# Layer step of an RG-LRU, pooling and MLP block on eight cores: the front rebuilt around 512 columns a core

### Which function is being tuned?

```python
h = rmsnorm(x, norm_mix_g)
u_x, u_gate, u_pool = split(h @ w_in)                 # 2048 -> 3 x 1024
xc, new_conv = causal_conv(u_x, conv_buf, conv_w, conv_b)          # width 4, depthwise
r = sigmoid(xc @ w_a + b_a); i = sigmoid(xc @ w_x + b_x)           # per head of 128, 8 heads
a = exp(-8 * r * softplus(-lam)); mult = sqrt(1 - a * a)           # mult = 1 at position 0
hs = scan(h[t] = a[t] * h[t-1] + xc * i * mult)                    # over all positions
y_lru = hs * gelu(u_gate)
y_pool = (window_means(u_pool) - u_pool) @ w_pool * scale          # windows 2, 4, 8, 16
x = x + concat(y_lru, y_pool) @ w_out
x = x + relu(rmsnorm(x, norm_mlp_g) @ w_up) ** 2 @ w_down          # 2048 -> 8192 -> 2048
y = rmsnorm(x, norm_final_g)
```

### What does the change do?

Each core now works on exactly 512 columns; the new tokens are dealt so that core 7 has none, core 6 has two and the others one, and starts of sequences are handled by small flag columns on VectorE in place of masks. The scan's input is one matmul of 512 columns per term. The gate products are plain fp32 with unsplit weights that are loaded once (1 MiB), two matmuls a head in place of twelve. The decay is computed with one step fewer, and GpSimd's five products a head are gone: what is left of them is on VectorE. GpSimd's three weight splits go back to VectorE. The pool branch is projected before the gate branch, and the output projection begins with the pool's half. The low part of a unit is written over its raw slot; there are 10 slots, and a slot is loaded again once TensorE has used the unit. The first unit comes in four parts. The up and down projections and the end of the kernel are as before, but for the slots.

```diff
-COLS = PROMPT + OLD + 1
-HALF = COLS // 2
-OWN_AT = PROMPT - OWN
-SAMPLE = COLS - 1
-H0_AT = SAMPLE - 1
-T = COLS - OWN_AT
+COLS = PROMPT
+CELL = 64
+OWN_AT = COLS - CELL - 1
+T = 68
+TURN_AT = COLS - T
 HALO_AT = OWN_AT - POOL_BUF
 GROWS = COLS - HALO_AT
-PROWS = GROWS + POOL_BUF
+SAMPLES = 2
+PROWS = GROWS + SAMPLES * POOL_BUF
 EXT = OLD + COLS
+LEAD = 2
+FLAGGED = COLS // CELL + 1
+FLAGS = FLAGGED * 3
 BANK = 512
 UNIT = 4 * BANK
 X_PER = 4
-RAW_COLS = X_PER * COLS
 X_UNITS = KC // X_PER
 ROW_TILES = [(r, min(P, HALO_AT - r)) for r in range(0, HALO_AT, P)] + [(HALO_AT, GROWS)]
-def whole_rows(rows):
-    return rows // 16 * 16
-RESTS = [t for t, (_, rows) in enumerate(ROW_TILES) if rows > whole_rows(rows)]
-RAW, SLOTS = 7, 3
+RAW, SLOTS = 10, 3
...
-_fill = [("ga", k) for k in range(GK)] + [("po", k) for k in range(GK)]
-def _fills(n):
-    return [_fill.pop(0) for _ in range(n)]
-BETWEEN = {}
-def _gates(m, before=0):
-    units = [("rg", m)] + _fills(before + 1)
-    BETWEEN[units[-1]] = m
-    return units
-AHEAD = 3
-STREAM = [("ux", m) for m in range(AHEAD)] + _fills(4) + _gates(0)
-for _m in range(AHEAD, HEADS):
-    STREAM += [("ux", _m)] + _gates(_m - 2)
-STREAM += _gates(HEADS - 2, 2) + _gates(HEADS - 1, 2)
-assert not _fill
-WP_BEFORE = 6
-STREAM += [("out", k) for k in range(WP_BEFORE)] + [("wp", 0)] + [("out", k) for k in range(WP_BEFORE, KC)]
+STREAM = [("ux", 0), ("ux", 1), ("ux", 2), ("po", 0), ("po", 1), ("ux", 3), ("po", 2), ("po", 3), ("ux", 4),
+          ("po", 4), ("po", 5), ("ux", 5), ("po", 6), ("po", 7), ("ux", 6), ("ga", 0), ("ga", 1), ("ga", 2),
+          ("ux", 7), ("ga", 3), ("ga", 4), ("ga", 5), ("ga", 6), ("wp", 0), ("ga", 7)]
+STREAM += [("out", k) for k in (*range(HEADS, KC), *range(HEADS))]
 STREAM += [("up", b * KC + k) for b in range(BLOCKS) for k in range(KC)]
 STREAM += [("down", k) for k in range(FK)]
 INDEX = {key: w for w, key in enumerate(STREAM)}
-WIDTH = {"rg": 2 * P}
-LOADS = ([("w", 0)] + [("x", r) for r in range(X_UNITS)] + [("w", w) for w in range(1, AHEAD)]
-         + [("row", t) for t in range(len(ROW_TILES))] + [("w", w) for w in range(AHEAD, len(STREAM))])
+GATE_AT = [INDEX[key] for key in (("po", 1), ("po", 2), ("po", 4), ("po", 6), ("ga", 0), ("ga", 2), ("ga", 3), ("ga", 7))]
+UX_BANK = [0, 1, 5, 0, 1, 0, 1, 0]
+W_PARTS = 4
+FIRST_ROWS = 3
+LOADS = ([("w", 0)] + [("x", r) for r in range(X_UNITS)] + [("w", 1)] + [("row", t) for t in range(FIRST_ROWS)] + [("w", 2)]
...
+         + [("row", t) for t in range(FIRST_ROWS, len(ROW_TILES))] + [("w", w) for w in range(3, len(STREAM))])
...
-EVAC_AFTER = [NORM_AFTER + 2] + _taken
...
+SLOT = {w: w % SLOTS for w in range(len(STREAM))}
+ROWS_AFTER = {t: 1 if t < FIRST_ROWS else 2 for t in range(len(ROW_TILES))}
+NORM_AFTER = 2
+UX = [INDEX["ux", m] for m in range(HEADS)]
+EVAC_AFTER = [NORM_AFTER + 1, NORM_AFTER + 2] + [u + 3 for u in UX[2:]]
+CONV_AFTER = [NORM_AFTER + 1, NORM_AFTER + 3, UX[2] + 3] + [u + 4 for u in UX[3:]]
+GATES_AFTER = [GATE_AT[0] + 1] + [g + 2 for g in GATE_AT[1:]]
+DECAY_AFTER = [GATE_AT[0] + 2] + [g + 2 for g in GATE_AT[1:5]] + [GATE_AT[5] + 3, GATE_AT[6] + 4, GATE_AT[7] + 2]
+ROOT_AFTER = [GATE_AT[0] + 3] + [g + 4 for g in GATE_AT[1:5]] + [GATE_AT[5] + 3, GATE_AT[6] + 5, GATE_AT[7] + 3]
+SCAN_AFTER = ROOT_AFTER
+POOL_ROWS_AFTER = UX[HEADS - 1] + 3
+TURN_POOL_AT = INDEX["ga", 4]
+POOLED_AFTER = TURN_POOL_AT + 3
+Y_POOL_AFTER = INDEX["wp", 0] + 3
+GATE_ROWS_AFTER = GA_END + 3
+TURN_GATE_AT = GA_END + 4
+GELU_AFTER = GA_END + 6
+Y_LRU_AFTER = GELU_AFTER + 1
...
-        place("raw", [P, RAW, RAW_COLS])
+        place("raw", [P, RAW, UNIT])
+        place("raw_lo", [P, RAW, UNIT], F32R, 0)
         place("w_hi", [P, SLOTS, UNIT], F32R)
-        place("w_lo", [P, SLOTS, UNIT], F32R)
-        place("gate_w_hi", [P, GATE_SLOTS, 2 * P], F32R)
-        place("gate_w_lo", [P, GATE_SLOTS, 2 * P], F32R)
...
         def split_of(w):
-            if STREAM[w][0] == "rg":
-                slot = STREAM[w][1] % GATE_SLOTS
-                return b["gate_w_hi"][:, slot, :], b["gate_w_lo"][:, slot, :]
-            return w_hi[:, SLOT[w], :], w_lo[:, SLOT[w], :]
-        def low_done(w):
-            if w in POOL_LOW:
-                return pool_lo_ready, POOL_LOWS.index(w) + 1
-            return lo_ready, VECTOR_LOWS.index(w) + 1
+            return w_hi[:, SLOT[w], :], b["raw_lo"][:, LOAD_OF["w", w] % RAW, :]
...
-                        sp.wait_ge(*low_done(n))
+                        sp.wait_ge(*used(n))
...
-                for w in POOL_LOWS:
-                    if POOL_LOW[w] == m:
-                        high, low = split_of(w)
-                        pool.wait_ge(hi_ready, w + 1)
-                        pool.tensor_tensor(low, raw_of(w), high.bitcast(F32), ALU.subtract).then_inc(pool_lo_ready, 1)
-                u = xc[m % 3]
-                pool.wait_ge(xi_ready, m + 1)
-                pool.tensor_tensor(tanh_x[:], u[:], masks[:, 1, :], ALU.mult).then_inc(masked, 1)
-                pool.wait_ge(masked, 2 * m + 1)
-                pool.tensor_tensor(u[:], u[:], masks[:, 0, :], ALU.mult).then_inc(masked, 1)
-                pool.wait_ge(masked, 2 * m + 2)
-                pool.wait_ge(recip_ready, m + 1)
-                pool.tensor_tensor(u[:], u[:], q[:], ALU.mult).then_inc(scaled, 1)
...
-            def gate_product(m, g):
-                w = INDEX["rg", m]
-                wh, wl = (v.rearrange("p (g e) -> p g e", g=2) for v in split_of(w))
-                if g == 0:
-                    pe.wait_ge(hi_ready, w + 1)
-                    pe.wait_ge(*low_done(w))
-                    pe.wait_ge(xc_lo_ready, m + 1)
-                out = take_pair(("ax"[g], m))
-                terms = ((wh, xc_hi), (wh, xc_lo), (wl, xc_hi))
-                for t, (a, x) in enumerate(terms):
-                    for n in range(2):
-                        mm = pe.matmul(out[:, n, :], a[:, g, :], x[:, n * HALF:(n + 1) * HALF], start=(t == 0), stop=(t == 2))
-                mm.then_inc(gates_mm if g == 0 else gates_used, 1)
...
+            def gate_products(m):
+                pe.wait_ge(gates_in, 16)
+                pe.wait_ge(xc_ready, m + 1)
+                if m > 0:
+                    pe.wait_ge(tanh_ready, 2 * m)
+                for g in range(2):
+                    pe.matmul(ps[:, 2 + g, :], w_rg[:, m, g, :], xc[m % 3][:], start=True, stop=True).then_inc(gate_mm, 1)
...
-                        for which in range(2):
-                            pe.wait_ge(pair_left[which], 1 + max(before for p, before in PAIR.values() if p == which))
-                        pe.wait_ge(y_lo_ready, 1)
-                    if n >= PARTS[1].start:
-                        pe.wait_ge(y_lo_ready, 2 + n - PARTS[1].start)
+                    if n == HEADS:
+                        pe.wait_ge(ext_ready, HEADS)
+                        pe.wait_ge(tanh_ready, 2 * HEADS)
+                    if n >= HEADS:
+                        pe.wait_ge(y_lo_ready, n - HEADS + 1)
+                    else:
+                        pe.wait_ge(lru_lo_ready, 1)
                     y_hi, y_lo = (lru_hi, lru_lo) if n < HEADS else (pool_hi, pool_lo)
-                    stream_rows(w, y_hi[:, n % HEADS, :], y_lo[:, n % HEADS, :], 0, T, n == 0, n == KC - 1)
-                    if n == KC - 1:
+                    stream_rows(w, y_hi[:, n % HEADS, :], y_lo[:, n % HEADS, :], 0, T, n == HEADS, w == OUT_END)
...
+            def gate_tanhs(m):
                 act.wait_ge(lru_c_ready, 1)
-                if g == 0:
-                    act.wait_ge(gates_mm, m + 1)
+                for g, tile in enumerate((t_a[m % 2], t_x)):
+                    if g == 0 and m >= 2:
+                        act.wait_ge(lru_done, m - 1)
+                    if g == 1 and m >= 1:
+                        act.wait_ge(xi_ready, m)
+                    act.wait_ge(gate_mm, 2 * m + g + 1)
+                    act.activation(tile[:], ps[:, 2 + g, :], ACT.Tanh, scale=0.5,
+                                   bias=half_bias[:, g * HEADS + m:g * HEADS + m + 1]).then_inc(tanh_ready, 1)
+            def decay_activations(m):
+                t = t_a[m % 2]
+                act.wait_ge(tanh_ready, 2 * m + 1)
+                if m == 0:
+                    act.wait_ge(pads_set, 3)
                 else:
-                    act.wait_ge(*used(INDEX["rg", m]))
-                act.activation(halves(tile[:]), pair(u), ACT.Tanh, scale=0.5,
-                               bias=half_bias[:, g * HEADS + m:g * HEADS + m + 1]).then_inc(pair_left[PAIR[u][0]], 1)
-            def decay_activations(m):
-                u = ("a", m)
-                act.wait_ge(pair_left[PAIR[u][0]], PAIR[u][1] + 1)
-                act.activation(q[:], tanh_a[:], ACT.Exp, scale=lru_c[:, 1, m:m + 1],
+                    act.wait_ge(gated, m)
+                act.activation(mult, t[:], ACT.Exp, scale=lru_c[:, 1, m:m + 1],
                                bias=lru_c[:, 1, m:m + 1]).then_inc(decay_exp, 1)
```

(179 more changed lines are left out.)

441 lines of the change are left out of this document (195 added, 246 removed).

### What does the profiler show before the change?

The page is one execution under the profiler, slowest core; times in us unless marked ns, Lnnn a source line. Parts: engine busy times, 40 slices in busy tenths (PEclk is TensorE's granted clock), DMA queues, the critical chain, the costliest instruction groups (busy, mean ns, idle before and its releaser), DMA issues.

```text
span 693.6 us, 7415 instructions; the slowest of 8 cores (687.8 to 693.6 us)
## 1 busy us (share of the span) xinstructions
PE 604.6 (87%) x2954; PEld 391.4 (56%) x2954; DVE 546.7 (79%) x453; ACT 434.3 (63%) x361; POOL 124.9 (18%) x78
## 2 busy tenths in 40 slices
PE   1997958998665799899999999999999999999992
PEld 1994848987443465455565555554555455544551
DVE  5708889999999978888787887877877777777774
ACT  4656635567367656687766766766756566565662
POOL 0000424443375520000300500500400000000002
PEclk9998989999888899999999999999999999999997
DMA  8999433232575799999999999999999999999970
GB/s 248 340 265 330 149 129 116 82 113 77 194 235 181 230 194 321 338 344 348 343 325 337 349 345 343 323 339 334 346 340 341 326 343 338 346 346 330 342 234 32
DMA packets 30362, 189.64 MB, mean 273 GB/s; under 512 B 3312, under 2 KB 4624, under 8 KB 9708
## 3 DMA queue, kind: packets, MB, share of 16 engines
q1 hardware_dynamic: 29864, 187.68, 81.7%
q0 software_dynamic: 464, 1.49, 1.0%
HBM read 188.43 MB, written 0.73 MB: 273 GB/s over the span
## 4 chain that ended last, share of the span: by engine, by line
DMA 40%; DVE 27%; PE 10%; ACT 8%; issue 5%; ACTq 0%; DVEq 0%
DMA raw<-w_down 23%; DMA raw<-w_up 17%; DVE w_lo L890 13%; ACT w_hi L706 6%; PE ps L510 3%; PE ps L512 2%; PE ps L515 2%; DVE tanh_a L1028 2%; DVE xc L986 2%; DVE decay L1010 2%; DVE decay L1013 1%; DVE xc_lo L998 1%; PE ps L536 1%; DVE gate_w_lo L890 1%; DVE q L1015 1%
## 5 line engine op out<-in xcount | busy, mean ns | idle before, releaser
L890 DVE TENSOR_TENSOR w_lo<-raw,w_hi 128x2048 fp32r<-128x2048 f32 x165 | 396.8, 2415 | 99.3 <-ACT w_hi L706 98.6
L706 ACT ACTIVATE w_hi<-raw 128x2048 fp32r<-128x2048 f32 x168 | 320.8, 1916 | 145.9 <-DMA raw<-w_down 73.0
L515 PE MATMUL ps<-w_lo,f_hi 128*68 128x512 f32 x252 | 71.4, 405 | 7.4 <-DVE w_lo L890 6.3
L493 POOL TENSOR_TENSOR f_rows<-f_rows 68x512 f32<-68x512 f32 x16 | 35.8, 2266 | 208.7 <-ACT f_rows L780 208.7
L515 PE MATMUL ps<-w_lo,x_hi 128*68 128x512 f32 x256 | 70.5, 397 | 2.5 <-DVE w_lo L890 1.7
L510 PE MATMUL ps<-w_hi,x_hi 128*68 128x512 f32 x256 | 70.9, 399 | 1.3 <-ACT w_hi L706 1.3
L510 PE MATMUL ps<-w_hi,f_hi 128*68 128x512 f32 x252 | 69.4, 397 | 1.3 <-ACT w_hi L706 1.1
L512 PE MATMUL ps<-w_hi,x_lo 128*68 128x512 f32 x256 | 69.7, 394 | 0.0
L512 PE MATMUL ps<-w_hi,f_lo 128*68 128x512 f32 x252 | 68.4, 393 | 0.0
L565 PE MATMUL ps<-x_hi,w_hi 128*128 128x258 f32 x256 | 53.6, 292 | 16.0 <-DVE x_lo L1100 14.7
L515 PEld LDWEIGHTS ps<-w_lo,f_hi 128*68 128x68 f32 x252 | 30.7, 138 | 44.8 <-DVE w_lo L890 31.2
(11 more groups left out here) (171 smaller groups left out, 639.3 us busy)
## 6 DMA issues: line engine op xcount, KB each, us to landing
raw<-w_up SPq DMA_DIRECT2D x64, 1024.0 KB, 16.9
raw<-w_down SPq DMA_DIRECT2D x63, 1024.0 KB, 17.5
raw<-w_in SPq DMA_DIRECT2D x16, 1024.0 KB, 6.5
raw<-w_out SPq DMA_DIRECT2D x16, 1024.0 KB, 7.6
raw<-w_ux SPq DMA_DIRECT2D x8, 1024.0 KB, 8.1
raw<-x_cols SPq DMA_DIRECT2D x4, 1032.0 KB, 15.2
raw<-x_rows SPq DMA_DIRECT2D x3, 1024.0 KB, 21.8
raw<-w_rg SPq DMA_DIRECT2D x8, 128.0 KB, 3.8
```

Of the source, the lines that this page charges most:

```text
L493: pool.tensor_tensor(part, part, part, ALU.mult).then_inc(f_squared, 1)
L515: mm = pe.matmul(ps[0:rows, bank + c, :], high, wl[:, c * BANK:(c + 1) * BANK], start=False, stop=last)
L706: act.activation(split_of(w)[0], raw_of(w), ACT.Copy).then_inc(hi_ready, 1)
L890: dve.tensor_tensor(low, raw_of(w), high.bitcast(F32), ALU.subtract).then_inc(lo_ready, 1)
```

### How fast was the old version?

| | before |
|---|---|
| time, median of 3 (lowest, highest), us | 697.89 (693.74, 714.33) |
| the profiled execution: time, span, us | 695.42, 693.6 |
| spans of the 8 cores, us | 687.8 to 693.6 |
| TensorE matmul busy, us (share) | 604.6 (87%) |
| VectorE busy | 546.7 (79%) |
| ScalarE busy | 434.3 (63%) |
| GpSimd busy | 124.9 (18%) |
| moved by DMA, MB, mean GB/s | 189.64, 273 |

### What happened to the run time?

Faster: a run takes 6.5% less time than it did.

| | before | after |
|---|---|---|
| time, median (lowest, highest), us | 696.94 (693.74, 714.33) | 649.82 (649.2, 652.95) |
| ratio, 95% interval | | 0.9347 [0.9296, 0.9399] |
| span of the profiled execution, us | 693.6 | 647.4 |
| VectorE, ScalarE, GpSimd busy, us | 546.7, 434.3, 124.9 | 493.6, 430.4, 38.6 |
| moved by DMA, MB | 189.64 | 189.43 |

What follows compares the result with a forecast made beforehand. The weight stream was taken to bound the kernel, idling from 60 to 240 us where VectorE sets the pace. 40 to 45 us there plus 20 us for slots and order gave 698 - 65 = 633 us, range 606 to 662.

Steps and rivals of the forecast that it cites:

- the front: 60 to 240 us: the weight stream moves 158 GB/s, not 336, while VectorE, busy 167 of 180 us, sets the pace.
- The end hangs on the last weights: End of the kernel: the last wait is for w_down, landing at 672 us; the stream's tail of 22 us afterwards stays.
- VectorE's instructions get shorter once GpSimd is idle: 60 to 240 us: decay step from 1.52 to near 0.76 us, weight splits of 2.82 us each 0.4 us less.
- VectorE's work to the last scan: 60 to 240 us: VectorE keeps about 127 us of its 167, with 36 us net saved in the heads.
- TensorE does not shrink: 60 to 240 us: 512 columns cost two matmuls of 258, fp32 gates about three split products; TensorE's 142 us nearly bind.
- 20 us for ten slots and the pool's half first: Last heads: ten landing slots and the output's pool half ahead of the last scans keep the stream running, another 20 us.
- the 45 us of the front: 60 to 240 us: with work taken from VectorE, the 180 us become about 135 to 140, 40 to 45 us earlier.

### Why the prediction held, and the term of it that missed

The forecast was 633 us with a range from 606 to 662; the measured time is 649.8, and the direction was given a chance of 0.94. The main cause, stated outright: the front was paced by VectorE with GpSimd beside it, and while the front ran, the weight stream that sets the end stood half idle. With GpSimd's five products a head left out of the kernel before, and nothing else, the time fell from 702.1 to 673.7 us, 28 us where the whole change brought 46. With the fp32 gates as well it fell to 669.0. The remaining 14 us (19 if times on two chips are compared and not ratios) need the slots, the order of the stream, the columns and the shorter decay; no run here parts these four in the kernel before. Of the 28 us, the larger part is VectorE's instructions no longer waiting for GpSimd's, and not the shorter chain of each head. For the same splits and scans from 60 us to the last scan, VectorE's busy time fell from 171.9 to 132.1 us, while its idle time, all that a shorter chain can save, had been 12.9 us and rose to 21.4. The last scan came 31.3 us earlier. The count of VectorE's instructions matters less: with the gates alone in fp32, 20 us of VectorE's work were gone and the kernel gained 6 us.

*The end hangs on the last weights.* The forecast said that the stream runs at 336 GB/s to the end, that the front leaves it short, and that a tail of 22 us follows the last landing. So it is: the last scan ended 44.3 us earlier, the last landing came 46.3 us earlier (625.6 against 671.9 us), and the tail stayed at 22 us.

*VectorE's instructions get shorter once GpSimd is idle.* The decay step was expected near 0.76 us and took 0.69; a split was put at 0.4 us less and took 0.53 less. Where a single case can be followed, the loss is one whole wait, as the trace of the kernel before shows. GpSimd's and VectorE's instructions around one scan (start us, us, what):

```profile
197.47 3.22 POOL L477 TENSOR_TENSOR xc<-xc,tanh_x 128x516 f32<-128x516 f32 x1
200.63 4.78 POOL L462 TENSOR_TENSOR w_lo<-raw,w_hi 128x2048 fp32r<-128x2048 f32 x1
```

```profile
199.46 1.51 DVE L890 TENSOR_TENSOR gate_w_lo<-raw,gate_w_hi 128x256 fp32r<-128x256 f32 x1
...
201.09 5.41 DVE L1028 TENSOR_TENSOR_SCAN tanh_a<-decay,xc 128x516 f32<-128x516 f32 x1
206.54 0.20 DVE L1030 COPY h_own<-tanh_a 128x68 f32<-128x68 f32 x1
```

A scan of 1.23 us takes 5.41, because a split on GpSimd began 0.46 us ahead of it and ends at 205.41; from there to the scan's end it is 1.09 us. With GpSimd's products left out and its splits kept, the two scans that met such a split took 5.43 and 5.44 us and also ended 1.09 us after it. The split on VectorE of the small gate weights, 0.42 us without GpSimd's products, takes 1.51 and ends just after GpSimd's product did (200.69). The Trainium skill, "SBUF — State Buffer", section "SBUF: two separate sides", says that a VectorE instruction with two SBUF inputs and a GpSimd one that reads SBUF share a pair of ports under an exclusive lock, so that the later one waits for the whole of the other. The trace agrees: 5.41 us is the rest of GpSimd's 4.78 and a scan.

*VectorE's work to the last scan.* It was to fall by 40 us, from 167 to about 127. From 60 us to the last scan it fell by 55, from 171.9 to 116.9 us, so this saving was put too small.

*TensorE does not shrink.* Nearly right: a scan input of 48 matmuls of 512 columns takes 10.9 us, 0.227 us each, where two of 258 were put at 0.29; the gates in fp32 take 1.72 us a head (twelve split products, at 0.147 us, 1.76). That TensorE would then nearly bind is what the trace shows (20.0 of 20 us busy from 100 to 120 us, and no gap in the chain from 68 to 135 us), but its busy time must be read with care. With 30 us of matmuls left out of the scan's input, the round fell only from 18.1 to 15.8 us, VectorE's pace, and the kernel gained 3 us by the times and 10 by the ratios. The Trainium skill, "Perfetto Trace Analysis", section "Identifying the Most-Contended Engine", warns that the busy share of matmuls is a poor measure of how close TensorE is to its limit, since they are pipelined, and points to the weight loads' share; here the loads are busy 14.5 of the 20 us in which the matmuls show 20.0.

*The term that missed: 20 us for ten slots and the pool's half first.* It was added on top of the 45 us of the front, and on top nothing came: by the last scan 44.3 us were gained, at the last landing 46.3. The forecast had the stream run on during the last heads; from 150 to 200 us it moves 170 GB/s, hardly more than the 150 before, since a slot comes free only when TensorE has read it, and TensorE, granted 0.79 of its clock there on this core, sets the rate. The two parts do matter, but as a condition of the 45 us and not beside them: the fp32 gates and the idle GpSimd alone, with seven slots and the old order, gave 32 us, not 45. With seven slots the changed kernel took 13 us more, and with the scan's half of the output first 17 us more, as TensorE then waits 21.6 us for the scan's output (its last scan also came 15 us later, so some of that is the placing). Ten slots held until use are near the seven slots and three low parts of before, so by this reckoning most of what they are worth only pays for the longer hold; that was not measured by itself. Had this term been 2 us, the sum would have been 651.

### What carries over to other kernels?

Where a stream of weights sets the end, look for the stretch in which it is not moving, and ask which engine frees its slots there; the gain is what the last landing moves, no more. An engine that "helps" VectorE can cost it more than it takes: before counting its instructions, compare the mean of one VectorE shape with and without GpSimd running (0.69 and 1.52 us here). Parts that cover a wait (another order, deeper slots) added 2 us here on top of the faster front, yet cost 13 and 17 us when they were taken out one by one; size them by undoing them, not by adding them to the sum.

### What did the runs show of the hardware that was not expected?

Taking 23 us of instructions off VectorE alone, with GpSimd still at work, gave 6 us: GpSimd's busy time in the front rose from 79 to 93 us, and VectorE's idle time up to the last scan from 12.9 to 26.5.

In the profiled run of the changed kernel core 0 is granted 0.81 of TensorE's full clock (2.4 GHz) from 190 to 340 us. From 60 to 160 us it had 1.00, with TensorE busy 99.4 of the 100 us, then 0.82 and 0.65 in two stretches of 20 us. Length, busy us and the like of core 0, then of core 3:

```profile
190.00:340.00 150.00, 146.57 (x582) 88.64 (x581) 115.74 (x97) 102.57 (x91) 7.80 (x10) 0.81 0.97 305
```

```profile
190.00:340.00 150.00, 144.96 (x641) 86.95 (x641) 126.23 (x99) 111.74 (x91) 11.12 (x9) 0.98 1.00 315
```

Core 3, at 0.98, gets through 641 matmuls where core 0 gets through 582. Four matmuls of 512 columns take 1.05 us on core 0 at 0.81 and 0.93 us at 1.00. The cost is small: the two cores at that level, 0 and 1, end at 647.4 and 645.9 us, the other six between 639.9 (core 3) and 647.2 (core 6). From 340 to 630 us, at 1.00, core 0 makes up the lag with 1237 matmuls to core 3's 1184, and its DMA engines are busy 0.97 to 1.00 of the time throughout, so full slots ahead of TensorE probably cover most of it; no run here tests that.
